# Hybrid SSM and attention encoder layer on eight cores: an added GpSimd wait in the tail, and VectorE's parameter work split between evictions in the first block

**Profiler page.** One profiled execution on the slowest core, in us unless ns is written; L12 is line 12 of the kernel. 1 busy time (PEld: TensorE's weight loads), 2 busy tenths in 40 slices (PEclk: granted clock), 3 DMA queues, 4 the chain that ended last, 5 costly groups with the idle time before them and its releaser, 6 DMA issues. The chain is left out here.

```text
span 1279.4 us, 21132 instructions; the slowest of 8 cores (1258.9 to 1279.4 us)
## 1 busy us (share of the span) xinstructions
PE 1017.3 (80%) x6480; PEld 494.9 (39%) x6480; DVE 912.8 (71%) x1327; ACT 636.3 (50%) x1007; POOL 244.0 (19%) x260
## 2 busy tenths in 40 slices
PE   2868998747489889898898817677748999999995
PEld 0323443313245445454455413334413433333432
DVE  0376889547487777786876406789946888888874
ACT  1443553203244544554444248799845566565542
POOL 2000000010000000000000003345511545545443
PEclk9889999878799999999999957889869999999998
DMA  9955997975324444435234285677143566565552
GB/s 176 178 106 104 189 198 163 202 159 122 102 84 109 132 140 108 110 112 155 83 106 144 84 268 158 162 210 216 35 126 114 157 161 165 145 168 159 144 149 99
DMA packets 120781, 182.21 MB, mean 142 GB/s; under 512 B 51552, under 2 KB 92512, under 8 KB 116320
## 3 DMA queue, kind: packets, MB, share of 16 engines
q1 hardware_dynamic: 113904, 136.43, 35.9%
q0 software_dynamic: 6768, 44.44, 20.7%
HBM read 153.69 MB, written 61.08 MB: 168 GB/s over the span
## 5 line engine op out<-in xcount | busy, mean ns | idle before, releaser
L1374 DVE TENSOR_TENSOR sb_E<-sb_E,sb_x 128x1024 bf16<-128x1024 bf16 (+3 forms) x128 | 118.2, 964 | 54.6 <-ACT sb_E L1296 54.1
L1619 PE MATMUL ps<-sb_wgate,sb_h1T 128*128 128x512 bf16 x512 | 117.8, 384 | 6.3 <-ACT sb_sg L1566 6.3
L401 PE MATMUL ps<-sb_x,sb_wu 128*128 128x512 bf16 x480 | 110.2, 388 | 12.6 <-DVE sb_ust L436 12.6
L1296 ACT ACTIVATE sb_E<-ps 128x1024 bf16<-128x1024 f32 (+5 forms) x144 | 108.4, 809 | 21.7 <-PE ps L1319 21.0
L1319 PE MATMUL ps<-sb_Qb,sb_Kb 64*128 64x256 bf16 (+3 forms) x544 | 54.2, 276 | 66.1 <-ACT sb_E L1296 29.8
L1260 POOL TENSOR_TENSOR sb_mixn<-sb_nz,sb_rd 128x512 bf16<-128x512 f32 (+1 forms) x36 | 73.1, 2031 | 125.8 <-DVE sb_nz L1398 125.6
L1561 ACT ACTIVATE sb_h1b<-sb_h 128x1024 bf16<-128x1024 f32 x32 | 33.8, 1057 | 122.9 <-DVE sb_h L1648 122.9
L1345 PE MATMUL ps<-sb_E,sb_Vb 128*64 128x256 bf16 (+4 forms) x1088 | 85.1, 278 | 7.1 <-DVE sb_E L1374 2.9
L1648 DVE TENSOR_TENSOR sb_h<-sb_h,sb_xo 128x1024 f32<-128x1024 f32 x32 | 84.8, 2650 | 5.9 <-DVE sb_h L1644 5.9
L863 PE MATMUL ps<-sb_x,sb_wk 128*128 128x512 bf16 x288 | 74.3, 404 | 11.9 <-PEq L578 11.9
L1519 POOL TENSOR_TENSOR sb_et<-sb_et,sb_h 128x1024 f32<-128x1024 f32 x32 | 75.8, 2369 | 12.0 <-DVE sb_et L1629 12.0
(11 more groups left out here) (199 smaller groups left out, 2032.6 us busy)
## 6 DMA issues: line engine op xcount, KB each, us to landing
sb_xo<-xo SPq DMA_DIRECT2D x32, 512.0 KB, 5.0
out<-sb_et SPq DMA_DIRECT2D x32, 512.0 KB, 5.4
sb_x<-xs POOLq DMA_DIRECT2D x15, 1024.0 KB, 12.1
sb_x<-xn POOLq DMA_DIRECT2D x9, 1024.0 KB, 8.4
u_d<-sb_ust SPq DMA_DIRECT2D x128, 64.0 KB, 5.8
sb_Ub<-u_d SPq DMA_DIRECT2D x32, 256.0 KB, 4.6
v_d<-sb_Vs SPq DMA_DIRECT2D x9, 768.0 KB, 6.7
sb_Vb<-v_d SPq DMA_DIRECT2D x9, 768.0 KB, 9.6
```

Of the source, the lines that this page charges most:

```text
L401: ins = q.matmul(B.pair(k)[:, (ct % 2) * 512:(ct % 2) * 512 + 512], lhsT=w[:, kt, ct * 128:(ct + 1) * 128], rhs=x[:, kt, :], start=(kt == ...
L1296: B.emptied(k, q.activation(out=E[n % NE][:, 0:2 * m].rearrange("p (h m) -> p h m", h=2), in_=B.pair(k).rearrange("p (h m) -> p h m", h=2) ...
L1374: q.tensor_tensor(out=ev, in0=ev, in1=tv, op=ALU.mult).then_inc(s_prob, 1)
L1619: ins = q.matmul(B.pair(k)[:, 512 * h:512 * h + 512], lhsT=h1T[t % 2][:, kt, :], rhs=X.wgate[:, kt, 512 * h:512 * h + 512], start=(kt == 0 ...
```

**Starting point.**

| | us |
|---|---|
| median of 3 runs (lowest, highest) | 1291.69 (1284.59, 1313.70) |
| the profiled execution's own time | 1280.98 |
| its span, slowest core (core 4) | 1279.4 |
| spans of the 8 cores | 1258.9 to 1279.4 |
| PE busy | 1017.3 (80%) |
| DVE busy | 912.8 (71%) |
| ACT busy | 636.3 (50%) |
| POOL busy | 244.0 (19%) |

**Computes.**

```python
hn = rms_norm(h, norm_pre[i])
u_s, z_s, q, k, v, z_n = split(hn @ w_in[i])                 # 1024 -> 3072
y_s = s5_bidirectional(u_s, a_re, a_im, log_dt, b, c, d)     # 32 groups x 16 channels, 64 complex states
y_s = gelu(y_s);  y_s = y_s * sigmoid(y_s @ w_glu + b_glu) * silu(z_s)
y_n = neighborhood_attention_2d(q, k, v, na_rpb) * silu(z_n)
mix = concat([y_s, y_n]) @ w_out[i]
h = h + rms_norm(mix, norm_post[i])
e = rms_norm(p[i] @ w_ple[i], ple_norm[i])
h = h + sigmoid(h @ w_ple_gate[i]) * e
```

**Modification.** In the tail, GpSimd's last addition in step t now waits also until VectorE's x addition of tile t (of tile 31 in the steps after it) is done. In block_u, `powers` is cut in three: a head, and `turns(d, W)` for each of `Wre`, `Wim`; `coefs` is cut in two, `coefs` and `factors`. The pieces stand between single evictions, the first of them ahead of tile 1's z evictions. `cchunk` of odd tiles stands between the two z evictions. SyncE issues the parameter loads after all four parts of `wu` have landed, and the stores of B between its waits for the two u evictions, ahead of the tile's eight `u_d` stores. ScalarE's exponentials for dt come after the squares of tile 1.

```diff
@@ sp_prog of block_u
             P.d_npre.start(q.dma_start(out=P.npre[:], in_=dr["npre"]))
+            for p in range(4):
+                d_wu[p].wait(e, 0)
             for d in range(2):
                 d_par[d].start(q.dma_start(out=par[d][:], in_=dr["ssm_par"][d]))
...
                 B.wait_read(e, ("u", s, 0))
+                if s in d_chunk:
+                    ch = d_chunk[s]
...
+                    e.wait_ge(s_b, ch + 1)
+                    for ty in range(2):
+                        d_bst[cb].start(...)
                 B.wait_read(e, ("u", s, 1))
                 for g8 in range(8):
                     d_ust[b].start(q.dma_start(
...
                 if s in d_chunk:
-                    ch = d_chunk[s]
...
-                    e.wait_ge(s_b, ch + 1)
-                    for ty in range(2):
-                        d_bst[cb].start(...)
                     e.wait_ge(s_c, ch + 1)
@@ act_prog of block_u
-            for d in range(2):
-                d_par[d].wait(e, 0)
-                q.activation(out=dt[d][:], in_=par[d][:, 64:96], func=AF.Exp).then_inc(s_dt, 1)
             squares(e, q, 0)
...
                 if s + 1 < 16:
                     squares(e, q, s + 1)
+                if s == 0:
+                    for d in range(2):
+                        d_par[d].wait(e, 0)
+                        q.activation(out=dt[d][:], in_=par[d][:, 64:96], func=AF.Exp).then_inc(s_dt, 1)
@@ dve_prog of block_u
+            def turns(d, W):
+                CP(yi[:], W[:])
+                CP(yf[:], yi[:])
+                TT(W[:], W[:], yf[:], ALU.subtract)
+                e.settle(q.scalar_tensor_tensor(out=W[:], in0=W[:], scalar=0.0, in1=W[:], op0=ALU.is_lt, op1=ALU.add))
+                TS(W[:], W[:], 1e-6, ALU.max, 1.0 - 1e-6, ALU.min)
...
                 evict("u", s, 0)
                 if s in d_chunk:
                     bchunk(d_chunk[s])
+                if s == 2:
+                    powers(1)
+                if s == 3:
+                    turns(1, Wim[1])
+                    q.engine_nop().then_inc(s_y, 1)
+                if s in (4, 9):
+                    coefs(s // 5)
                 evict("u", s, 1)
+                if s == 1:
+                    powers(0)
+                if s == 2:
+                    turns(1, Wre[1])
                 if s % 2:
                     evict("z", s, 0)
+                    if s == 1:
+                        turns(0, Wre[0])
+                    if s == 9:
+                        factors(1)
+                    if s in d_chunk:
+                        cchunk(d_chunk[s])
                     evict("z", s, 1)
+                    if s == 1:
+                        turns(0, Wim[0])
+                        q.engine_nop().then_inc(s_y, 1)
+                if s == 4:
+                    factors(0)
...
-                if s in (1, 2):
-                    powers(s - 1)
-                if s == 4:
-                    coefs(0)
-                if s == 9:
-                    coefs(1)
-                if s in d_chunk:
+                if s % 2 == 0 and s in d_chunk:
                     cchunk(d_chunk[s])
@@ pool_prog of block_t
                 if t >= 3:
                     u = t - 3
+                    e.wait_ge(s["h1"], 2 * min(t, 31) + 2)
                     e.wait_ge(s["et"], u + 1)
                     q.tensor_tensor(out=et[u % NO][:], in0=et[u % NO][:], in1=h1[u % NH][:], op=ALU.add).then_inc(s["fin"], 1)
```

More of the change, by code:

```diff
@@ L268, in sp_prog @@
                 B.wait_read(e, ("u", s, 0))
+                if s in d_chunk:
+                    ch = d_chunk[s]
+                    d, q4, cb = ch // 4, ch % 4, ch % 2
+                    dst = dr["mats_d"][4 * q4:4 * q4 + 4]
+                    e.wait_ge(s_b, ch + 1)
+                    for ty in range(2):
+                        d_bst[cb].start(q.dma_start(out=dst[:, :, ty, d, :].rearrange("a p g -> p a g"),
+                                                    in_=Bst[cb][:, ty].rearrange("p (a g) k -> p a (g k)", g=2)))
                 B.wait_read(e, ("u", s, 1))
@@ L278, in sp_prog @@
                 if s in d_chunk:
-                    ch = d_chunk[s]
-                    d, q4, cb = ch // 4, ch % 4, ch % 2
-                    dst = dr["mats_d"][4 * q4:4 * q4 + 4]
-                    e.wait_ge(s_b, ch + 1)
-                    for ty in range(2):
-                        d_bst[cb].start(q.dma_start(out=dst[:, :, ty, d, :].rearrange("a p g -> p a g"),
-                                                    in_=Bst[cb][:, ty].rearrange("p (a g) k -> p a (g k)", g=2)))
                     e.wait_ge(s_c, ch + 1)
@@ L457, in powers @@
                 TS(Wim[d][:], yf[:], 1.0 / TWO_PI, ALU.mult, 0.5, ALU.add)
-                for W in (Wre[d], Wim[d]):
-                    CP(yi[:], W[:])
-                    CP(yf[:], yi[:])
-                    TT(W[:], W[:], yf[:], ALU.subtract)
-                    e.settle(q.scalar_tensor_tensor(out=W[:], in0=W[:], scalar=0.0, in1=W[:], op0=ALU.is_lt, op1=ALU.add))
-                    TS(W[:], W[:], 1e-6, ALU.max, 1.0 - 1e-6, ALU.min)
-                q.engine_nop().then_inc(s_y, 1)
             def coefs(d):
                 ar, ai = par[d][:, 0:32], par[d][:, 32:64]
-                b1 = par[d][:, 96:608].rearrange("p (g h) -> p g h", h=16)
-                b2 = par[d][:, 608:1120].rearrange("p (g h) -> p g h", h=16)
                 sgn = cst[:, C_SG:C_SG + 1]
@@ L496, in coefs, with factors @@
                 TS(t2[:], cim[:], sgn, ALU.mult)
+            def factors(d):
+                b1 = par[d][:, 96:608].rearrange("p (g h) -> p g h", h=16)
+                b2 = par[d][:, 608:1120].rearrange("p (g h) -> p g h", h=16)
                 creb, cimb, creg, cimg = [v[:].unsqueeze(2).broadcast_to([128, 32, 16]) for v in (cre, cim, t1, t2)]
```

**Estimate beforehand.** Tail bound by a loop through the stretched x addition, block_u by TensorE stalls behind VectorE's long pieces and a B buffer wait. 24 + 25.5 - 5 + 1.5 = 46 us saved: 1246 us, range 1229 to 1270.

**After the run.** The edit saved 2.9% of the run time.

The changed kernel takes 1250.91 us in the median of three runs (1250.19, 1250.91, 1313.62). Here and in all that follows, executions in which the cores of one die (0 to 3 or 4 to 7) show a lower clock and a clearly longer time, such as the last of these three, are left out of ratios and means. Against the kernel before, timed beside it, the ratio is 0.9705, with a 95% interval of 0.964 to 0.977. Against the 1291.69 us shown ahead that is 40.8 us less; the forecast was 45.7 less, 1246 us, in a range of 1229 to 1270.

A forecast was written before the change was run, and what follows sets the result against it.

The forecast's parts named there:

- The tail's wait: Tail: GpSimd's last addition stops stretching the x addition, the block passes to the first mix product; 24 us saved.
- the third rival: Tail: GpSimd's addition starts too late and is itself locked out, 10.9 us a tile, 36 us more than now; chance 0.03.
- the fourth: Tail: the x addition is slow for a cause other than GpSimd and stays at 2.9 us; total 1270; chance 0.03.
- The first rival: Tail: gate_e locks out GpSimd's power, 9.18 us per tile, gain 12 us in place of 24; chance 0.14.
- Powers and coefs in pieces: Block_u: shorter uninterrupted VectorE pieces save 25.5 us, of which 10.6 hang on the B buffer being free in time.
- B's stores: Block_u: issued earlier they cover the B buffer wait, but u_d stores stand behind them; 5 us lost, bounds 0 and 12.
- the second rival: Block_u: ust and B buffer waits on DMA take back the gain, 17 us in place of 5; chance 0.15 alone.
- The parameter loads: Start of block_u: loading parameters after wu brings tile 0 sooner, parameters ready near 37 to 40; 1.5 us gained.

The follow-up runs named there:

- e1: The kernel before with only the change's wait of GpSimd's last addition in the tail added: 1260.97 us, ratio 0.9801.
- e9: The changed kernel with GpSimd's last addition in the tail split into two halves of 512 columns: 1252.46 us, ratio 0.9758.
- e8: The changed kernel with VectorE's old order in block_u (powers, coefs and cchunk whole, at their old places): 1263.5 us, ratio 0.9813.
- e11: The changed kernel with wk loaded early, parameter loads and dt exponentials in their old place, three ust buffers, one semaphore for both parameter loads: 1244.48 us, ratio 0.9682.
- e10: The changed kernel with wk loaded early, parameter loads and dt exponentials in their old place, B's stores behind u_d and z: 1243.08 us, ratio 0.9648.
- e6: The changed kernel with B's stores back in their old place behind the u_d and z stores: 1247.38 us, ratio 0.9682.
- e7: The changed kernel with three ust buffers in place of two, and one semaphore for both parameter loads: 1246.96 us, ratio 0.9666.
- e3: The changed kernel with the 1 MB load of wk issued earlier, with x tile 7 in place of x tile 16: 1244.24 us, ratio 0.9673.
- e2: The changed kernel with the parameter loads and the dt exponentials back in their old place: 1252.9 us, ratio 0.9741.
- e4: The changed kernel with the parameter loads and dt exponentials in their old place and wk loaded early: 1244.93 us, ratio 0.9663.

**Why the prediction was right, and where it was not.**

**The tail's wait: right.** Forecast 24 us, measured 288.4 - 265.1 = 23.3, and 22.8 in e1. The x addition fell to 1.23 us in every tile as taken from tile 3. The block passed on to the first mix product, as that tile showed; its size was low, 2.00 us for 1.7 to 1.8, so 1.3 us and not 1.0 to 1.2. That changed little, since VectorE's round with it is the 8.51 us of the profile after, where the working has 8.3 to 8.5, and still under TensorE's 8.63. From x addition 3 to 31 the forecast had 240.0; it is 240.95. With the shorter end the tail gave 23.3 + 2.4 = 25.7 us, and e1 has 25.8 in the mean of the cores. GpSimd's addition starts 0.2 us after the x addition and takes its usual 2.36, so the third rival didn't occur, nor the fourth. By the rule of the Trainium skill ("SBUF — State Buffer", section "Who interferes with whom") an operation with two SBUF inputs is locked out while GpSimd reads, and one with a single SBUF input is not: the trace agrees, with 2.00 us for the products and 1.27 for the scaling from PSUM beside the same addition. e9 takes the half of the addition away from the product, and its time goes with it.

**The first rival, the lock moves to the power: it happens, and costs little.** In the tile at 1010.74 `gate_e` holds up the power for 1.34 us and the interval is 9.19, the rival's 9.18; this is so in four of the 24. But the rival had TensorE slack in such a tile, and it has none, 9.18 of 9.19 us busy. The longer intervals are made up by the shorter ones of 8.51, which gain on TensorE's 8.63. All 24 average 210.1 / 24 = 8.75, where the forecast has 8.70 and TensorE alone would have 8.63.

**Powers and coefs in pieces: right as a mechanism, worth half.** Until tile 13 no stall of TensorE on core 7 is over 4.4 us; the one at tile 10 is 4.33 where the working has 4.4, and TensorE is busy for 43.0 of 43 us from 177 to 220. The 25.5 us hung, for 10.6, on a buffer being free in time, and that was the wait of the next point. e8 has 11.6 us for the pieces (10.6 in the mean of the cores) with the `ust` wait present in both kernels; with the wait gone or nearly so, in e11 and e10, the restart comes to 253.3 and 254.5, against the forecast's 252.

**B's stores: the step that failed, by its size.** The term was 5 us, with bounds of 0 and 12; the forecast gave 22 in block_u where the profile has 5.8 and the mean of the cores 9, and nearly all the rest is here. The early order gained nothing (e6), so the 10.6 us that hung on the B buffer were lost to the wait for `ust`. e7 cuts that wait by two thirds and gains 6.0, e3 moves 1 MB out and gains 8.7 without ending the wait, and both with the old order of the parameters (e11) end at 253.3: 268.3 - 253.3 = 15 us is what DMA and the order of its loads held. That is the second rival, 17 us in place of 5, which I had at 0.15 alone. The rows for it were there: core 0 showed 11.2 us of this very wait, and I took it for the bound of one core when the change puts every core into the order that makes it. I also counted the DMA work of the stretch (79.6 us) as if it could be done at any time in it. But the stores of tiles 12 and 13 meet the loads of x and `wk` that GpSimd starts at 210; by e3 it matters what stands in the queues at that moment.

**The parameter loads: wrong, small.** Forecast 1.5 us gained; by e2 the restart comes 1.9 us later for it, within the scatter, and the ratio shows nothing. "Ready near 37 to 40, before they are asked" failed: 46.9, 9.3 us after they were asked. Tile 0 did come sooner, and `mean(2)` too where it had been late (core 4, 59.18 before, 53.35 after; core 7, 53.81 before, 55.07 after; 2.3 us in the mean of the cores). The working gave the parameters 15 us from 22.3; the first lay behind x's loads and beside `wz`, for which all cores wait 5.7 to 9.2 us, and the DMA engines were full (a share of 1.04 from 22 to 31 us and 1.02 from 31 to 47).

**Sum.** 24 + 25.5 - 5 + 1.5 = 46 was forecast; by the stages it is 23.3 in the tail and 5.8 in block_u, the latter made up of 11.6 for the pieces (e8) and -5.8 for the rest, of which 2.6 may be scatter. That makes 29.1, and 30.1 is what the longest span shows (1279.4 to 1249.3). The mean of the cores over all runs has 35. The median fell by 40.8. The 10.7 us between the profiled execution and the median of before, which I carried over, were not there after (1250.91 both). That the total came within 5 us of the forecast is therefore partly luck: the terms were some 11 us too high, block_u's alone some 13, and the median I started from was high as well, 1291.69 where the runs of before that count in the next batch have a median of 1285.4.

**What stays open.** What sets the spread of the cores in the unchanged middle, 10 to 23 us. In the profiled executions the cores that are slow there mostly have the lower clock there (in after 692.8 us at 0.880 and 676.3 at 0.897), and which is cause and which effect no run shows. Why cores 0 to 3 of the last batch's chip had less than the full clock in the tail is open as well. The intervals of the ratios, 3 to 6 us either way, are too wide to rank e3, e4, e7 and the combinations.

**What to carry to other kernels.**

When two engines that lock each other out, as VectorE and GpSimd do here, each have one long operation per round, look for the engine with slack and make the other's operation wait (one semaphore, e1: 26 us) so that the block falls on work outside the loop; splitting it further gains little once another engine is the bound (e9: 2 us in the tail). Compare cores at the same granted clock before such a small gain is called none, and take the mean of the cores when the slowest one changes from run to run. When stalls are removed from a stretch where the DMA engines are busy 0.8 and more, don't price the DMA at a part of one core's wait: list which buffer comes next for every store and which bulk loads start in that stretch, and move those that nobody needs yet (e3). Before a load is put behind another, read in each consumer's queue what stands behind its wait.

**What the runs showed of the hardware.**

Issuing eight stores of 64 KB from SyncE took 5.5 us at 201, with a DMA share of 0.77, and 16.1 us at 214, with 1.06 and 1.08: where the DMA engines were full, the queue that issues took three times as long, and all that stood behind it waited. In e3, whose queues hold the load of x there but not that of `wk`, the longest issue of eight on the same core is 8.2 us. A full share alone isn't enough for the 16: in e10, core 1, the eight at 210 took 6.7 us at a share of 0.98. Eight cores with the same program and the same work spread over 16 us in blocks where nothing was changed, and in another order each time. In the changed kernel's tail a GpSimd addition that reads SBUF took VectorE's product of two SBUF inputs from 0.68 to 2.00 us, and left the scaling with one input in PSUM at 1.27.
